# A fourth place outside the ring for expert weights, output projections by column half, and two scatter products of a pair moved

## The edit

- A fourth place outside the ring, `spare_work`: the 4096 words of the arena that hold silu_g, act, actT and y_rows in a pair. Granule 3 of each layer goes there, after attention's end in layer 0 and after the last lnT item has been filled in layer 1. It leaves the ring, whose granules behind it (4, 5, 9, 10, ...) each move up by one. The first loads are now 0, 1, 6, 3, 2, 4, 7, 5, 9, 8.
- The items of the output projection: half 0 of all four tiles, then half 1, with the turns and logits between the products of half 1. In layer 1 three of the products stand among the convolution's items, now (0, 0), (1, 0), (0, 1) in place of (0, 0), (0, 1), (1, 0). `updates` gives the count of updates of x after which a half is done; `residual` takes its two scratch rows by turns and waits for the update before.
- Scatter products 6 and 7 of a pair no longer stand between the products by wu of the next pair: 6 comes behind the turn of the next rows, 7 behind the turn of the activations. VectorE's additions of the two move in the same way.
- `keep_warm` ahead of the mixture has three products in place of four. On GpSimd the first reciprocal root of the router's norm in layer 1 now comes after the last window's, with the other three.

```diff
--- before.py
+++ after.py
@@ -132,25 +132,20 @@
     return o
 
 
-def product_and_route(kind):
-
-
-    o = []
-    for t in range(T):
-        o += [(kind, (t, 0), "V")]
-        if t == T - 1:
-            o += [("affT", (0,), "S")]
-        if t:
-            o += [("hT", (t - 1, 0), "V"), ("hT", (t - 1, 1), "S")]
-        o += [(kind, (t, 1), "V")]
-        if t == 1:
-            o += [("shift", (), "V")]
-        if t:
-            o += [("logit", (t - 1,), "V")]
-    o += [("hT", (T - 1, 0), "V"), ("hT", (T - 1, 1), "S"), ("logit", (T - 1,), "V")]
-    o += [("affT", (1,), "V")]
+def product_and_route(kind, opened=()):
+
+
+    def turn(t):
+        return [("hT", (t, 0), "V"), ("hT", (t, 1), "S")]
+
+    def logit(t):
+        return [("logit", (t,), "V")]
+
+    o = [(kind, (t, 0), "V") for t in range(T)] + [(kind, (0, 1), "V"), (kind, (1, 1), "V")] + turn(0) + [("shift", (), "V")]
+    o += [(kind, (2, 1), "V")] + turn(1) + logit(0) + turn(2) + logit(1)
+    o += [(kind, (3, 1), "V"), ("affT", (0,), "S")] + logit(2) + turn(3) + logit(3) + [("affT", (1,), "V")]
     ada, sel = (conditioning(EARLY + LATE + (kind == "pw2"))[i:i + 2] for i in (0, 2))
-    return o + ada + [("slotT", (), "V")] + sel
+    return [item for item in o if item not in opened] + ada + [("slotT", (), "V")] + sel
 
 
 def mix_items():
@@ -187,9 +182,10 @@
     o += [g] + pair("fwd", 2) + [a] + pair("inv", 2)
     g, a = glu(3, 1)
     o += [g] + pair("fwd", 3) + swish(2) + [a] + pair("inv", 3) + pair("fwd", 4)
-    o += [("pw2", (0, 0), "V")] + swish(3) + pair("inv", 4) + pair("fwd", 5)
-    o += [("pw2", (0, 1), "V")] + pair("inv", 5) + swish(4) + [("pw2", (1, 0), "V")] + swish(5)
-    return o + product_and_route("pw2")[3:]
+    opened = [("pw2", at, "V") for at in ((0, 0), (1, 0), (0, 1))]
+    o += opened[:1] + swish(3) + pair("inv", 4) + pair("fwd", 5)
+    o += opened[1:2] + pair("inv", 5) + swish(4) + opened[2:] + swish(5)
+    return o + product_and_route("pw2", opened)
 
 
 L0, MIX, CONV = l0_items(), mix_items(), conv_items()
@@ -202,6 +198,12 @@
     return PLACES[(layer == 1, kind, args)]
 
 
+def updates(layer, t, half=1):
+
+    kind = ("mix", "pw2")[layer]
+    return 8 * layer + sum(item[0] == kind for item in ITEMS[:place(layer, kind, t, half) + 1])
+
+
 def bank_of(n):
 
     start = max(s for s in (0, len(L0), IN_L1) if s <= n)
@@ -216,8 +218,9 @@
 
 
 SPARE = ((SLOTS, SLOTS + 1, SLOTS + 2), (15, 16, 17))
-SPARED = SPARE[0] + SPARE[1]
-FIRST_LOADS = (0, 1, 6, 2, 3, 7, 4, 5, 8)
+SPARE_WORK = 3
+SPARED = SPARE[0] + SPARE[1] + (SPARE_WORK,)
+FIRST_LOADS = (0, 1, 6, 3, 2, 4, 7, 5, 9, 8)
 
 
 ORDER = ([("ada", b) for b in range(4)] + [("mixin", 0), ("mixin", 1), ("band", 0)]
@@ -386,6 +389,8 @@
         y_rows = cut(D)
         token_iota = cut(N)
         spare = [cut(SLOT_WORDS), hT[:, :, :].rearrange("p a b -> p (a b)")]
+        spare_work = arena[:, silu_g.offset:silu_g.offset + SLOT_WORDS]
+        assert token_iota.offset == silu_g.offset + SLOT_WORDS
         spare_parts = [xn_flat[:, 2 * D:4 * D], g1_row[:, :], ada_rows[:, :, :].rearrange("p a b -> p (a b)")]
 
 
@@ -444,7 +449,7 @@
         ctx_arrived = [sem(f"ctx_arrived{t}") for t in range(CT)]
         modulated_v, modulated_s = sem("modulated_v"), sem("modulated_s")
         slot_in = [sem(f"slot_in{q}") for q in range(SLOTS)]
-        spare_in = [sem(f"spare_in{i}") for i in range(3)]
+        spare_in = [sem(f"spare_in{i}") for i in range(4)]
         moe_used = sem("moe_used")
         ones_set, cond_ready, filled, drained_v, drained_s = map(
             sem, ("ones_set", "cond_ready", "filled", "drained_v", "drained_s"))
@@ -585,6 +590,10 @@
                     sp.wait_ge(drained_v, drains("V", place(1, "inv", len(WINDOWS) - 1, 1)))
                 elif i == 1:
                     sp.wait_ge(filled, place(l, "logit", T - 1) + 1)
+                elif i == 3 and l == 0:
+                    sp.wait_ge(o_done, HEADS)
+                elif i == 3:
+                    sp.wait_ge(filled, place(1, "lnT", len(WINDOWS) - 1, 1) + 1)
                 else:
                     sp.wait_ge(xn_saved, 16 * T * (l + 1))
                     sp.wait_ge(x_updated, 8 * l + 8)
@@ -592,7 +601,7 @@
                     sp.wait_ge(rows_in[0], 16 * (PAIRS // 2 * l + 1))
 
             def load_spare(l, n, i):
-                load_granule(l, n // 12, n % 12, (*spare, None)[i], spare_in[i])
+                load_granule(l, n // 12, n % 12, (*spare, None, spare_work)[i], spare_in[i])
 
             def load_slot(l, n):
                 g = GRANULE[(f"moe{l}", n)]
@@ -602,7 +611,10 @@
             def load_first_pairs(l):
 
                 for n in FIRST_LOADS:
-                    if n in SPARE[0]:
+                    if n == SPARE_WORK:
+                        spare_free(l, 3)
+                        load_spare(l, n, 3)
+                    elif n in SPARE[0]:
                         spare_free(l, SPARE[0].index(n))
                         load_spare(l, n, SPARE[0].index(n))
                     else:
@@ -788,14 +800,14 @@
                     w = ukv.rearrange("p (h e) -> p h e", h=HEADS)[:, :, NOPE:NOPE + VD]
                     last = nc.tensor.matmul(B, kvT[:, kt * 128:(kt + 1) * 128], w, start=True, stop=True)
                 elif kind == "mix":
-                    if args[0]:
+                    if n >= len(L0) + 2:
                         mix_part(n, 0, K8 - 1)
                     pe.wait_ge(o_done, HEADS)
                     last = mix_part(n, K8 - 1, K8)
                 elif kind in ("hT", "h1T"):
                     t, half = args
                     if kind == "hT":
-                        pe.wait_ge(x_updated, 8 * l + 2 * t + 2)
+                        pe.wait_ge(x_updated, updates(int(l), t))
                     else:
                         pe.wait_ge(xn_ready, NORM[("n1", 1)] + t + 1)
                     rows = x if kind == "hT" else xn
@@ -1016,7 +1028,10 @@
 
             def arrived(l, j, q):
 
-                if isinstance(j, int) and 12 * j + q in SPARED:
+                if isinstance(j, int) and 12 * j + q == SPARE_WORK:
+                    pe.wait_ge(spare_in[3], 16 * (l + 1))
+                    rows = spare_work
+                elif isinstance(j, int) and 12 * j + q in SPARED:
                     i = SPARED.index(12 * j + q) % 3
                     pe.wait_ge(spare_in[i], (16, 16, 48)[i] * (2 * l + j + 1))
                     if i == 2:
@@ -1051,7 +1066,7 @@
                             for kk in range(2):
                                 last = one_row(2 * (q - q0 + i) + kk, (w[kk], w[2 + kk]), lhs, bank)
                             last.then_inc(moe_used, 1)
-                            if scattering is not None:
+                            if scattering is not None and q + i < 6:
                                 scatter_part(scattering, q + i)
                         continue
                     w = arrived(l, j, q), arrived(l, j, q + 1)
@@ -1059,7 +1074,7 @@
                         last = one_row(2 * (q - q0) + kk, (w[0][kk], w[1][kk]), lhs, bank)
                         if kk == 3:
                             last.then_inc(moe_used, 2)
-                        if scattering is not None and kk % 2:
+                        if scattering is not None and kk % 2 and q + kk // 2 < 6:
                             scatter_part(scattering, q + kk // 2)
 
             def scatter_part(g, i):
@@ -1086,11 +1101,15 @@
                 if not last_pair:
                     pe.wait_ge(silu_done, 2 * g + 2)
                     turn_rows(l, j + 1, 1 - odd)
+                if not first:
+                    scatter_part(g - 1, 6)
                 pe.wait_ge(act_done, 2 * g + 2)
                 for k in range(K8):
                     last = transpose(PS[:, 2 + k // 4, (k % 4) * 128:(k % 4 + 1) * 128], act[:, k::K8])
                     if k % 4 == 3:
                         last.then_inc(aT_filled, 1)
+                if not first:
+                    scatter_part(g - 1, 7)
                 pe.wait_ge(aT_drained_v, g + 1)
                 pe.wait_ge(aT_drained_s, g + 1)
                 half_products(l, j, 8, actT, 4)
@@ -1101,7 +1120,7 @@
                     pe.wait_ge(scat_added, g * 8 + 8)
 
             def mixture(l):
-                keep_warm(4)
+                keep_warm(3)
                 turn_rows(l, 0, 0)
                 pair(l, 0, 0)
                 pair(l, 1, 1)
@@ -1161,7 +1180,7 @@
                     return
                 if kind in ("mix", "pw2") and args[1] == 1:
                     t = args[0]
-                    act_e.wait_ge(x_updated, 8 * l + 2 * t + 2)
+                    act_e.wait_ge(x_updated, updates(l, t))
                     m = NORM[("n2", l)] + t
                     square(m, x[:, t, :], xn[:, t, :])
                     return
@@ -1412,7 +1431,10 @@
 
             def residual(l, t, half, B):
 
-                tmp = ada_rows[:, half, :]
+                mine = updates(l, t, half)
```

(19 more changed lines are left out.)

## The program it belongs to

```
for l in range(DEPTH):
    ...
        y = jnp.concatenate([pool, attn], axis=-1) @ mix_w_out[i]      # layer 0
    ...
        y = conformer_conv(h, *conv_args)                              # layer 1, ends in u @ w_pw2 + b_pw2
    ...
    x = x + g1 * y
    h2 = modulate(rms_norm(x, norm2_g[l]), sh2, sc2)
    x = x + g2 * expert_choice_moe(h2, router_w[l], exp_wg[l], exp_wu[l], exp_wd[l])

def expert_choice_moe(h, router_w, wg, wu, wd):
    b, n, d = h.shape
    cap = CAPACITY_FACTOR * n // N_EXPERTS
    aff = jax.nn.softmax((h @ router_w).astype(jnp.float32), axis=-1)
    gate, idx = lax.top_k(aff.swapaxes(1, 2), cap)
    xs = jax.vmap(lambda hb, ib: hb[ib])(h, idx)
    a = jnp.einsum('becd,edf->becf', xs, wg)
    u = jnp.einsum('becd,edf->becf', xs, wu)
    y = jnp.einsum('becf,efd->becd', jax.nn.silu(a) * u, wd) * gate[..., None].astype(h.dtype)
    return jax.vmap(lambda yb, ib: jnp.zeros((n, d), h.dtype).at[ib.reshape(-1)].add(yb.reshape(-1, d)))(y, idx)
```

## Where the time went without the edit

| | |
|---|---|
| time, median of three | 1548.9 us (1544.6 to 1551.72) |
| profiled execution, its own time | 1544.04 us |
| its span | 1542.1 us |
| mean granted clock of TensorE | 0.984 of full speed |
| TensorE matmuls busy | 1418.3 us (92%) |
| VectorE busy | 432.8 us (28%) |
| ScalarE busy | 230.2 us (15%) |
| DMA | 500.08 MB, mean 324 GB/s |

### Its profile

How to read it: one execution, slowest core, us unless ns; L and a number is a source line. 1 busy time by engine, 2 the same in 40 slices (tenths; PEclk the granted TensorE clock), 3 DMA queues, 4 the chain that set the end, 5 groups by cost and what they waited for, 6 DMA issues and landing times.

```text
span 1542.1 us, 15155 instructions
## 1 busy us (share of the span) xinstructions
PE 1418.3 (92%) x5813; PEld 586.7 (38%) x5813; DVE 432.8 (28%) x884; ACT 230.2 (15%) x469; POOL 70.9 (5%) x155
## 2 busy tenths in 40 slices
PE   5999999988999989899989999997999898999996
PEld 3544555443333332332324444453433333323322
DVE  2234667341111121111214323524012211111113
ACT  3223333111010100010003112121101000100001
POOL 1001000000000000000000300001000000000001
PEclk9999999999999999999999999998999999999999
DMA  9736683259999999999999004229999999999995
GB/s 358 263 134 235 227 300 154 82 222 382 426 400 428 427 428 428 427 428 428 421 419 365 5 0 164 95 90 348 429 415 412 428 428 428 428 429 428 423 421 218
DMA packets 77233, 500.08 MB, mean 324 GB/s; under 512 B 7752, under 2 KB 8799, under 8 KB 48766
## 3 DMA queue, kind: packets, MB, share of 16 engines
q1 hardware_dynamic: 71502, 484.10, 76.9%
q0 software_dynamic: 2304, 8.39, 1.4%
q10 hardware_dynamic: 3376, 6.86, 1.2%
HBM read 493.03 MB, written 6.31 MB: 324 GB/s over the span
## 4 chain that ended last, share of the span: by engine, by line
PE 66%; DMA 25%; DVE 5%; issue 1%; SPq 1%; ACT 1%; POOL 0%; POOLq 0%; DVEq 0%; ACTq 0%
PE PS L1039 28%; DMA ring<-in_exp_wg_dram 11%; DMA ring<-in_exp_wu_dram 9%; PE PS L837 7%; PE PS L1071 5%; PE PS L710 4%; PE PS L868 4%; DMA ring<-in_exp_wd_dram 3%; PE PS L681 3%; PE PS L910 3%; PE PS L693 2%; PE PS L766 2%; PE PS L762 2%; PE PS L931 1%; PE PS L852 1%
## 5 line engine op out<-in xcount | busy, mean ns | idle before, releaser
L1039 PE MATMUL PS<-ring,arena 128*64 128x512 f32 x2880 | 666.7, 601 | 43.3 <-DMA ring<-in_exp_wg_dram 19.1
L1039 PEld LDWEIGHTS PS<-ring,arena 128*64 128x64 f32 x2880 | 220.7, 138 | 458.1 <-issue 417.2
L1741 DVE TENSOR_TENSOR x<-x,PS 128x512 f32<-128x512 f32 x128 | 87.9, 687 | 465.7 <-PE PS L1071 465.7
L1071 PE MATMUL PS<-arena 128*128 128x512 f32 x256 | 141.5, 641 | 3.7 <-DVE arena L1768 3.2
L837 PE MATMUL PS<-ring,hT 128*128 128x512 f32 x256 | 113.9, 600 | 0.0
L1352 ACT ACTIVATE arena<-PS 128x512 f32<-128x512 f32 x32 | 17.4, 594 | 462.3 <-PE PS L1039 462.3
L1768 DVE SCALAR_TENSOR_TENSOR arena<-PS,arena,g_row 128x512 f32<-128x512 f32 x32 | 22.5, 746 | 218.3 <-PE PS L1039 218.3
L1071 PEld LDWEIGHTS PS<-arena 128*128 128x128 f32 x256 | 38.3, 188 | 105.1 <-issue 96.9
L681 PE MATMUL PS<-ident,arena 128*128 128x128 f32 (+4 forms) x393 | 54.1, 277 | 21.9 <-DVE arena L1759 18.0
L837 PEld LDWEIGHTS PS<-ring,hT 128*128 128x128 f32 x256 | 48.7, 192 | 59.8 <-issue 59.1
L1354 ACT ACTIVATE arena<-PS 128x512 f32<-128x512 f32 x16 | 9.6, 597 | 340.8 <-PE PS L681 340.8
(11 more groups left out here) (183 smaller groups left out, 1077.6 us busy)
## 6 DMA issues: line engine op xcount, KB each, us to landing
ring<-in_exp_wg_dram SPq DMA_DIRECT2D x62, 2048.0 KB, 16.0
ring<-in_exp_wd_dram SPq DMA_DIRECT2D x62, 2048.0 KB, 19.8
ring<-in_exp_wu_dram SPq DMA_DIRECT2D x56, 2048.0 KB, 17.8
ring<-in_ada_w_dram SPq DMA_DIRECT2D x24, 2048.0 KB, 10.1
ring<-in_conv_w_pw_dram SPq DMA_DIRECT2D x6, 2048.0 KB, 19.6
hT<-in_exp_wu_dram SPq DMA_DIRECT2D x4, 2048.0 KB, 15.2
ring<-in_mix_w_out_dram SPq DMA_DIRECT2D x2, 2048.0 KB, 18.9
arena<-in_exp_wu_dram SPq DMA_DIRECT2D x2, 2048.0 KB, 7.8
```

What stands on the lines that cost most here:

```text
L1039: last = nc.tensor.matmul(PS[64 * e:64 * e + 64, bank + half, :], lhs[:, k, 64 * e:64 * e + 64], w[e][:, half * N:(half + 1) * N], start=k ...
L1071: nc.tensor.matmul(PS[:, 6 + i % 2, :], hot[:, (i // 2) * 128:(i // 2 + 1) * 128], y_rows[:, (i % 2) * N:(i % 2 + 1) * N], start=True, sto ...
L1741: v.tensor_tensor(part, part, PS[:, 6 + i % 2, :], ALU.add).then_inc(scat_added, 1)
```

## Timing with the edit

Run time stayed within half a per cent, down by 0.24%.

The changed kernel takes 1544.88 us, the median of 20 executions (1542.08 to 1549.19); the kernel before takes 1549.06 us on the same chip (20 executions, 1543.82 to 1554.24). The ratio is 0.9976, with a 95% interval of 0.9967 to 0.9985: about 4 us faster, where 10 were forecast. In a second comparison the changed kernel took 1546.42 us against 1547.91, ratio 0.9991 (0.9979 to 1.0003), a gain of 1.5 us that is not separated from none; so the gain is small, and its size is uncertain by some us.

The account below looks back on a forecast made before the run. The prediction took the weights' DMA, at 428 GB/s, to bound both mixtures. Granule 3 loaded early saves 4.9 us a layer, 9.8 in all: 1548.9 - 9.8 = 1539.1, rounded to 1539 us, range 1533 to 1546.

Parts of the forecast that it names:

- No change over 1 us in the chain from the output projection to the gather: Ahead of both mixtures: projection, logits, choice and gather set when TensorE starts on the experts; expected change at most 1 us.
- 4.9 us less in each layer's stream, so 9.8 us in all: Idle DMA gaps before both mixtures: granule 3, 2 MB at 428 GB/s, lands early, saving 4.9 us a layer.
- TensorE has room to consume the earlier granule: Inside the mixtures: TensorE can use granule 3 earlier, as it waits 11.6 us for wg and wu in layer 0.
- I count 0 to 1 us: Inside the mixtures: moved scatter products fill part of TensorE's 9.0 us activation wait, mostly becoming weight waits; gain 0 to 1 us.
- The other side: Ahead of the mixtures: late second halves of x bunch small work, delaying token choice about 7 us a layer, giving 1553 us.

## Looking back

### Why the prediction was wrong

**The outcome.** The kernel is faster, by about 4 us and not by the 9.8 forecast (1548.9 to 1539), and in a second comparison by 1.5 us (1546.42 against 1547.91, ratio 0.9991, 0.9979 to 1.0003). That 1544.88 us lie inside the range of 1533 to 1546 is luck: two steps missed, and a gain that nobody had counted made up for part of it. The main cause of the measured outcome is a gain and a loss. The fourth place together with the moved scatter products makes the kernel 7.5 us faster (1540.01 us against 1547.53 with the old order kept); the new order of the output projection takes most of that back: 4.8 us return when one wide product is put between the small work again (1546.42 us against 1541.63), because the clock of TensorE then no longer falls there.

**No change over 1 us in the chain from the output projection to the gather, since TensorE "was not starved of matmuls in the gaps shown".** This step failed; the change there was put at 1 us at most and was about 5. It counted matmuls, and their number is indeed the same. But the new order puts two turns and two 16-column logits back to back ahead of the last output product, and the granted clock fell there: 0.83 and 0.74 around 1039 us in the trace after the change, 1.00 in the same stretches before. The last product, 7.03 us before, took 8.67 us in layer 0 and 9.70 in layer 1. All that comes later waits for it, because logits, choice and gather form one chain. With one wide product moved between the two groups, and the rest of the new order kept, the last product took 7.11 us, and the mixtures started 3.7 and 5.5 us earlier. Of the 5.5 us, 3.9 are carried over from layer 0 (the first mixture ended at 819.20 us in place of 823.10), and the product and the logit ahead of it add about 3.4 (9.79 + 2.55 against 7.11 + 1.86 us); a matmul group near 821 us that took 5.37 us in the trace with the product moved, and 3.70 in the other, takes 1.7 back. Against the kernel before, the product is only 1.6 us of the 4.3 by which the first mixture starts late; from 339 to 361 us the granted clock was also lower (0.58 after the change, 0.84 before), and how the rest divides isn't shown. The Trainium skill, "TensorE: Matmul & The Clock Gate", section "What's actually happening", states two levels, 1.2 and 2.4 GHz, set by how busy TensorE has been of late. The trace agrees in so far as the fall comes behind thin work, but TensorE is shown as busy in all of it (5.00 of 5.00 us at a granted clock of 0.83).

**A 2 MB granule loaded ahead is "4.9 us less in each layer's stream, so 9.8 us in all".** This step failed too; it is the term that made up the whole forecast, and alone it measured 0.3 us. That the bytes come in ahead was right, that the time keeps them was not. The stretch read was the middle of a mixture, 480 to 600 us, where the DMA is saturated. In the first two pairs it isn't what binds: TensorE waited for no weights from the mixture's start at 362 us to 519 us, and the DMA paused near the second pair's end because every slot was full (402 GB/s from 422 to 452 us, and no load issued from 424.4 to 443.2 us). A granule that is early there only makes the pause longer. The place of granule 3 is also used once in a layer and frees no slot of the ring. With the place alone the DMA moved 2.1 MB less in the first 120 us of the mixture, exactly the granule, and the kernel took 1547.22 us against 1547.53.

**"TensorE has room to consume the earlier granule", since it waits 11.6 us for wg and wu.** Those waits were real, but the first of them came at 519 us, with the fourth pair's weights. Room in the later pairs is no help to a lead that is lost in the first two.

**"I count 0 to 1 us" for the moved scatter products.** Alone they gave 2.5 us by the medians, not clear of zero. With the fourth place they are worth 7.2 us (1547.22 to 1540.01), so the sum of separate terms was the wrong form as well. What the traces show of it: TensorE's pace in the first pairs goes from 54.8 to 52.3 us a pair, slots come free sooner, and the last weight load of the first mixture goes out at 781.2 us before, 781.7 with the place alone, 779.0 with the scatter products alone and 778.5 with both. So most of that lead comes from the scatter products, and the place adds 0.5 us to it; the mixtures' spans shrink by 2.2 us each with both parts, by 1.1 and 0.1 with the scatter products alone. Before the change the third pair's activations were turned 138.8 us after the mixture's first product (500.79 - 361.96), after it 133.9 us (500.15 - 366.29). The second pair's activations show what was filled, before:

```profile
445.99 1.17 PE L681 MATMUL PS<-ident,arena 128*128 128x128 f32 x8 [1.10 <-DVE arena L1759]
447.89 2.37 PE L1039 MATMUL PS<-ring,arena 128*64 128x512 f32 x10 [0.73 <-DVE arena L1762]
```

and after:

```profile
447.00 1.02 PE L1086 MATMUL PS<-arena 128*128 128x512 f32 x2
447.86 1.05 PE L693 MATMUL PS<-ident,arena 128*128 128x128 f32 x8
448.75 1.02 PE L1086 MATMUL PS<-arena 128*128 128x512 f32 x2
449.70 2.80 PE L1054 MATMUL PS<-ring,arena 128*64 128x512 f32 x12
```

The two scatter products (L1086) now stand where TensorE had waited 1.10 and 0.73 us for VectorE, and they no longer lengthen the stretch of products.

**The other side.** The way named in which the forecast could fail, a later choice of tokens by the new order, did happen, at 4.3 us in layer 0 and 3.1 in layer 1 and not 7. With one wide product put back and the order of the second halves and VectorE's waits kept, the first mixture started at 362.3 us, 0.3 after the kernel before; so in layer 0 it was the clock and not bunched work of VectorE.

**What stays open.** Only 4.4 of the 7.5 us that the place and the scatter products gain are found in the traces of single executions. The kernel before varies by 11 us between executions and the one with both parts by 1.6; a TensorE with less slack may be hurt more by falls of the clock inside a mixture, as one execution of the order alone suggests (0.66 and 0.84 in its last pairs, mixtures of 461 us), but a long execution of the kernel before was never traced. Nor was it shown that the new order put alone into the kernel before costs its 5.9 us (1553.38 against 1547.53) by the clock: the one execution traced had none of the fall ahead of its mixtures and was 2.2 and 2.4 us longer inside them. And that the clock is what costs the 4.8 us in the changed kernel rests on three traces, two with the fall and one, with the product moved, without.

### What to carry to other kernels

Read the limit of a stage at the place where the change acts, not in its steady middle: a prefetch into an idle gap is worth only what the next stretch can keep, and if the consumer sets the pace while the buffers are full, the lead is returned as an idle producer. Speeding the consumer up there and bringing data in earlier can each be worth little alone and more together (here 2.5, 0.3 and 7.5 us), so try both before either is dropped. When the order of TensorE's work is changed, look for thin work (turns, products of few columns) gathered in one place, and keep a wide product between such groups where the result is on a chain that everything waits for (here 4.8 us).

### What the runs showed of the hardware

- The granted clock fell although TensorE was issued work without a gap: it fell behind 128-column turns and 16-column products in both traces of the changed kernel (0.83 and 0.81 from 1034 to 1039 us), in both layers, but not in the one trace of the new order alone (1.00). In layer 1 the product behind it took 9.8 us against 7.1, a loss of 2.7 us.
- In the kernel before, the core moved 427 GB/s from HBM into SBUF over 303 us on end (482 to 785 us). The Trainium skill, "HBM Reference", section "Specifications (TRN2)", gives about 425 GB/s for a core that streams alone; the trace agrees.
- Inside the mixtures the clock also fell, where TensorE had just waited 2 to 3 us for weights. Both traces of the changed kernel have these falls at the same places: 0.83 from 630 to 640 us behind a wait of 2.9 us, 0.86 and 0.87 from 700 to 710 us behind 2.7 us, 0.83 from 800 to 810 us behind 2.1 us. What such a fall costs was not measured.
